# Re-pairing the expert units of a mixture-of-experts stage, with separate slots and signals for their weight loads

## The chip, the core and the metric

The kernel runs on one core of a Trainium2 chip. The metric is the device time of one execution in microseconds (us). Engines are named as the profile names them: PE multiplies matrices (PEld is its weight load), DVE, ACT and POOL work on vectors, scalars and indices, and SP here only issues transfers.

## The reference

Two trunk layers run over 128 context tokens and 256 latent tokens, 384 rows in all. Each layer mixes the tokens (Fourier, attention and recurrence heads) and then sends every row through 8 of 64 small experts and one shared expert. The change lies in the expert part:

```python
_, eidx = lax.top_k(jnp.where(emask, biased, -jnp.inf), TOP_K)        # 8 of 64 experts a row
...
hg = jnp.einsum('td,edf->tef', h, p['w_gate'])                        # (1024 x 128) an expert
hu = jnp.einsum('td,edf->tef', h, p['w_up'])                          # (1024 x 128)
act = jax.nn.silu(hg) * hu * gates[:, :, None].astype(h.dtype)
routed = jnp.einsum('tef,efd->td', act, p['w_down'])                  # (128 x 1024)
```

All is float32, so an expert's three matrices are 3 x 512 KB = 1.573 MB, and 64 experts are 100.7 MB a layer. 384 x 8 = 3072 rows of 4 KB are gathered for the experts and as many are scattered back.

## The kernel before

**Units.** The 3072 routed rows are laid into 56 units of 128 places, each unit made of two halves (windows) of 64 places (`WIN`). DVE ranks the experts by load and computes places on the chip, so shapes and instruction counts are fixed whatever the routing. The 16 experts with most rows (`WHOLE`) have a unit each; the other 48 have a half each, two experts to a unit (24 `PAIRED` units); 16 units are spare, and their 32 halves (`NXW`) take what overflows. A spare half that no expert needs is computed all the same, on whatever lies in its slot, but its three loads are skipped (`cond=e < E`, L645).

**Order.** The 56 units run in 8 turns of 7: pair, whole, pair, spare, pair, whole, spare. They ask for 2, 1, 2, 0, 2, 1, 0 loads of 1.573 MB where spares are skipped.

**Slots.** All 96 loads of a layer (64 experts, 32 spare halves) go round one ring of 7 slots (`XSLOT`): four in `slab`, one in `h_hi_slot`, two in `ring`. `loads` (L531) is the order, `load_slot` (L543) the place, and one semaphore a slot counts all three matrices of a load. SP issues the loads in that order (L655 to L661): load i waits until the second down product (`Yb`, L1158) of the unit that used load i-7 is done, then `load_owner` reads the expert's number and issues gate, up and down.

**PE, unit by unit** (L1164 to L1171): `turn_rows(n+1)` transposes the gathered rows (L1129), `turn_act(n-1)` the activations (L1150), `up(n)` makes the gate and up products (L1143, 32 matmul passes), `down(n-1)` the down products (L1158, 8 passes). `up(n)` waits for all loads of unit n, the down matrices among them:

```python
for half in range(2):
    _, full, level = expert_slot(n, half)
    pe.wait_ge(full, level(l))
```

**Beside it**, POOL gathers the rows of unit n+5 (L725) and scatters those of unit n (L732), ACT and DVE copy between the stages. The stage before it, the routing on DVE (L1691 to L1799), ends in the places and in `owner_i`, the list of experts that SP reads.

Of the kernel before, what the change touches and what calls it, by code (L numbers as in the profile page):

```python
# [18 lines left out]
ALU = mybir.AluOpType  # L19
# [3 lines left out]
P = 128  # L23
# [8 lines left out]
LAYER_DVE = 159  # L32
# [4 lines left out]
WHOLE = 16  # L37
PAIRED = 24
NXW = 32
EMPTY = 65536  # L40
NOBODY = 255
XSLOT = 7
# [107 lines left out]
def trunk_program(nc, T, CF, CM, y_prompt, y_sample, new_k, new_v, new_state):  # L150
# [22 lines left out]
    with ctx:  # L173
# [258 lines left out]
        xslot_full = [sem(f"xslot{s}_full") for s in range(XSLOT - NSLOT)]  # L432
# [91 lines left out]
        UNITS_BY_KIND = {"whole": list(range(WHOLE)), "pair": list(range(WHOLE, WHOLE + PAIRED)),  # L524
                         "spare": list(range(WHOLE + PAIRED, NUNITS))}
        order_of_units = []
        loads, loads_of_unit = [], []
        for turn in range(8):
            for kind in ("pair", "whole", "pair", "spare", "pair", "whole", "spare"):
                u = UNITS_BY_KIND[kind].pop(0)  # L530
                owners = {"whole": [u], "pair": [u, u + PAIRED], "spare": [E + u - WHOLE - PAIRED, E + u - WHOLE - PAIRED + 16]}[kind]  # L531
                loads_of_unit.append([len(loads) + i for i in range(len(owners))] * (2 if kind == "whole" else 1))
                loads += [(len(order_of_units), w) for w in owners]
                order_of_units.append(u)
        assert sorted(order_of_units) == list(range(NUNITS)) and len(loads) == E + NXW

        def slot_uses(s):
            return sum(1 for i in range(len(loads)) if i % XSLOT == s)

        slot_layer = [fix_sum[r] + 48 * slot_uses(XSLOT - NSLOT + r) for r in range(NSLOT)]  # L540

        def load_slot(i):

            s, turn = i % XSLOT, i // XSLOT
            if s < XSLOT - NSLOT:
                where = slab_slots[s] if s < 4 else h_hi_slot[:, :]
                return where, xslot_full[s], lambda l: 48 * (l * slot_uses(s) + turn + 1)
            r = s - (XSLOT - NSLOT)
            return ring[:, r, 0:3 * D], slot_full[r], lambda l: l * slot_layer[r] + fix_sum[r] + 48 * (turn + 1)

        def expert_slot(n, half):
            return load_slot(loads_of_unit[n][half])
# [63 lines left out]
        def _(sp):  # L616
# [8 lines left out]
            for l in range(DEPTH):  # L625
# [7 lines left out]
                def load_owner(i, w):  # L633

                    dst, full, _ = load_slot(i)
                    sources = (w_gate_all, w_up_all, w_down_all)
                    if w < E:
                        e = sp.value_load(owner_i[0:1, w:w + 1], min_val=0, max_val=E - 1)
                        for k, src in enumerate(sources):
                            sp.dma_start(dst[:, k * D:(k + 1) * D], src[bass.ds(e + l * E, 1)].rearrange("o p n -> (o p) n")).then_inc(full, 16)  # L640
                    else:
                        e = sp.value_load(owner_i[0:1, w:w + 1], min_val=0, max_val=NOBODY)
                        for k, src in enumerate(sources):
                            sp.dma_start(dst[:, k * D:(k + 1) * D], src[bass.ds((e & (E - 1)) + l * E, 1)].rearrange("o p n -> (o p) n"),
                                         cond=e < E).then_inc(full, 16)  # L645

# [97 lines left out]
        def _(pe):  # L744
# [21 lines left out]
            for l in range(DEPTH):  # L766
# [365 lines left out]
                def up(n):  # L1132
                    for half in range(2):
                        _, full, level = expert_slot(n, half)
                        pe.wait_ge(full, level(l))
# [3 lines left out]
                    for j in range(NJ):  # L1139
                        for half in range(2):  # L1140
                            r = slice(WIN * half, WIN * (half + 1))
                            w = expert_slot(n, half)[0][:, 0:2 * D].rearrange("p (k j f) -> p j k f", k=2, j=NJ)
                            last = mm(bk[r, 0:2 * P].rearrange("p (k f) -> p k f", k=2), xT[:, n % 2, j, r], w[:, j, :, :],  # L1143
                                      start=(j == 0), stop=(j == NJ - 1))
# [7 lines left out]
                def down(n):  # L1152
                    banks.wait_emptied(pe, "AT", 0, n)
                    for c, stage in enumerate(("Ya", "Yb")):
                        bk = banks.claim(pe, stage, 0, n)
                        for half in range(2):
                            r = slice(WIN * half, WIN * (half + 1))
                            last = mm(bk[r, :], actT[:, n % 2, r], expert_slot(n, half)[0][:, 2 * D + c * 512:2 * D + (c + 1) * 512],  # L1158
# [270 lines left out]
        def _(dve):  # L1429
# [71 lines left out]
            for l in range(DEPTH):  # L1501
# [238 lines left out]
                ts(far, ranks[:, 0:E], float(WHOLE + PAIRED), float(WIN - PAIRED * P), ALU.is_ge, ALU.mult)  # L1740
# [7 lines left out]
                tt(over_base, spans[:, 0, :], room, ALU.subtract)  # L1748
# [11 lines left out]
                ts(far, own_place, -1.0, float(P * (WHOLE + PAIRED)), ALU.mult, ALU.add)  # L1760
                after(tt(over_b[:, :, :], over_a[:, :, :], over_tiles_e(over_base), ALU.add))
# [189 lines left out]
```

## Time and profile before

| what | value |
|---|---|
| median of 3 runs | 1698.65 us (1696.57 to 1702.98) |
| span of the profiled execution | 1704.6 us |
| PE busy | 1406.1 us (82% of the span) |
| DVE, ACT, POOL busy | 671.4, 408.3, 256.3 us |
| expert units of layer 0, first to last `up` | 414.4 to 793.4 us |
| expert units of layer 1, first to last `up` | 1246.7 to 1629.4 us |

The profile gives no other time for the execution that it took than its span; it lies 0.35% above the median of the runs that were not profiled. The expert stages are 45% of it. The views used below are the page, busy time and transfer rate by stretch, instructions in order of time, and waits.

### The profile page before, as it was taken

How to read it: one execution, taken by the hardware profiler on the slowest of the kernel's cores; microseconds unless marked ns; L12 is line 12 of the kernel's file. 1: busy time of each engine (PE TensorE's matmuls, PEld its weight loads, DVE VectorE, ACT ScalarE, POOL GpSimd, SP SyncE). 2: the span in 40 equal slices, each digit the busy share in tenths (PEclk: the TensorE clock that was granted, in tenths of full speed). 3: DMA queues.
4: the chain of work that ended last, by engine and by line, in shares of the span. 5: the costliest groups of instructions: out<-in, count | busy, mean ns of one | idle time of the engine just before them, and what ended most of it. 6: DMA issues, size and time to landing. Idle time of an engine off the chain costs nothing.

```text
span 1704.6 us, 23713 instructions
## 1 busy us (share of the span) xinstructions
PE 1406.1 (82%) x8772; PEld 962.6 (56%) x8772; DVE 671.4 (39%) x1382; ACT 408.3 (24%) x788; POOL 256.3 (15%) x273
## 2 busy tenths in 40 slices
PE   4799687986999999997059996888889999999942
PEld 2598465954555555554028875676655555555521
DVE  4422767153332222222743347633523222222246
ACT  2324425021222222221013344321112122222201
POOL 1000000001322222231010000000023232322200
PEclk9799857977999999999579996699889999999975
DMA  9553202126988888885874412122469888888853
GB/s 319 206 183 118 105 31 109 50 87 233 362 305 317 328 333 324 305 332 181 340 257 173 141 70 99 41 99 99 180 252 358 333 313 307 324 294 298 328 207 154
DMA packets 126098, 378.96 MB, mean 222 GB/s; under 512 B 28224, under 2 KB 33152, under 8 KB 122784
## 3 DMA queue, kind: packets, MB, share of 16 engines
q1 hardware_dynamic: 86976, 291.31, 46.2%
q0 software_dynamic: 35552, 60.97, 10.1%
q10 hardware_dynamic: 3456, 25.17, 3.6%
q8 instruction: 71, 1.16, 0.3%
q14 instruction: 43, 0.35, 0.1%
HBM read 480.36 MB, written 64.75 MB: 320 GB/s over the span
## 4 chain that ended last, share of the span: by engine, by line
PE 71%; DVE 16%; DMA 6%; issue 4%; ACT 2%; SPq 0%; DVEq 0%; ACTq 0%; POOLq 0%
PE bank L1143 25%; PE bank L1158 11%; PE bank L1129 7%; PE bank L1050 5%; PE bank L771 4%; PE bank L772 4%; PE bank L773 4%; DVE aT L1843 4%; DMA ring<-in_w_ada 3%; DVE aT L1580 1%; PE bank L1066 1%; DMA ring<-in_w_in 1%; PE bank L790 1%; PE bank L1114 1%; PE bank L976 1%
## 5 line engine op out<-in xcount | busy, mean ns | idle before, releaser
L1143 PE MATMUL bank<-slab,xT 128*64 128x256 f32 x2112 | 301.5, 396 | 20.6 <-issue 20.5
L1143 PEld LDWEIGHTS bank<-slab,xT 128*64 128x64 f32 x2112 | 180.6, 142 | 104.2 <-issue 38.2
L732 POOL DMA_INDIRECT sums_scratch<-h,row_table x112 | 112.8, 1007 | 538.6 <-PE bank L1129 438.4
L1826 DVE TENSOR_TENSOR work<-work,bank 128x128 f32<-128x128 f32 x112 | 32.3, 288 | 399.1 <-ACT work L1405 399.1
L1143 PE MATMUL bank<-ring,xT 128*64 128x256 f32 x960 | 152.7, 392 | 9.6 <-issue 9.6
L1158 PE MATMUL bank<-slab,work 128*64 128x512 f32 x528 | 147.3, 592 | 1.5 <-DVE work L1832 1.5
L1405 ACT ACTIVATE work<-bank 128x128 f32<-128x128 f32 x112 | 31.1, 278 | 457.5 <-PE bank L1143 457.5
L1815 DVE COPY h<-bank 128x512 f32<-128x512 f32 x112 | 77.5, 692 | 127.0 <-PE bank L1158 127.0
L1143 PEld LDWEIGHTS bank<-ring,xT 128*64 128x64 f32 x960 | 90.1, 140 | 44.8 <-issue 14.8
L1143 PE MATMUL bank<-h_hi_slot,xT 128*64 128x256 f32 x512 | 108.5, 396 | 6.4 <-issue 6.4
L1492 DVE TENSOR_TENSOR w_lo<-ring,w_hi 128x2048 fp32r<-128x2048 f32 x24 | 55.0, 2292 | 122.3 <-ACT w_hi L1229 122.3
L1129 PEld LDWEIGHTS bank<-consts,big 128*128 128x128 f32 x544 | 60.8, 145 | 68.3 <-issue 51.7
L1809 DVE COPY xT<-bank 128x512 f32<-128x512 f32 x112 | 77.5, 692 | 54.7 <-PE bank L1129 54.5
L1392 ACT ACTIVATE xT<-bank 128x512 f32<-128x512 f32 x112 | 67.1, 599 | 114.6 <-PE bank L1129 114.6
L1129 PE MATMUL bank<-consts,big 128*128 128x128 f32 x544 | 77.7, 288 | 16.0 <-DMA big<-rows_scratch,token_table 16.0
L1050 PE MATMUL bank<-big,ring 128*128 128x384 f32 x256 | 84.9, 488 | 0.0
L1179 PE MATMUL bank<-consts,aT 128*128 128x128 f32 x48 | 11.8, 428 | 88.4 <-DVEq L1846 88.4
L1398 ACT ACTIVATE h<-bank 128x512 f32<-128x512 f32 x112 | 67.0, 598 | 68.5 <-PE bank L1158 68.5
L725 POOL DMA_INDIRECT big<-rows_scratch,token_table x68 | 69.1, 1017 | 90.5 <-DVE token_table L1799 64.8
L1050 PEld LDWEIGHTS bank<-big,ring 128*128 128x128 f32 x256 | 80.1, 314 | 3.7 <-DVE mod L1464 0.2
L790 PE MATMUL bank<-ring,scond_wide 128*32 128x512 f32 x384 | 56.4, 724 | 29.8 <-DMA ring<-in_w_ada 29.8
L1229 ACT ACTIVATE w_hi<-ring 128x2048 fp32r<-128x2048 f32 x24 | 46.0, 1916 | 142.6 <-PE bank L773 87.6
(334 smaller groups left out, 2324.9 us busy)
## 6 DMA issues: line engine op xcount, KB each, us to landing
slab<-in_w_gate SPq DMA_DIRECT2D x112, 512.0 KB
slab<-in_w_up SPq DMA_DIRECT2D x112, 512.0 KB
slab<-in_w_down SPq DMA_DIRECT2D x112, 512.0 KB
ring<-in_w_ada SPq DMA_DIRECT2D x24, 2048.0 KB
ring<-in_w_gate SPq DMA_DIRECT2D x52, 512.0 KB
ring<-in_w_up SPq DMA_DIRECT2D x52, 512.0 KB
ring<-in_w_down SPq DMA_DIRECT2D x52, 512.0 KB
slab<-sums_scratch ACTq DMA_DIRECT2D x24, 1024.0 KB, 11.5
```

Source lines behind the costliest of these rows:

```text
L725: pool.indirect_dma_start(x_slots[n % XBUF], None, rows_dram, bass.IndirectOffsetOnAxis(ap=token_table[:, u:u + 1], axis=0), bounds_check= ...
L732: pool.indirect_dma_start(sums_dram, bass.IndirectOffsetOnAxis(ap=row_table[:, u:u + 1], axis=0), y_rows[:, n % 3, :], None, bounds_check= ...
L771: mm(out, a[0], b[0], start=start, stop=False)
L772: mm(out, a[0], b[1], start=False, stop=False)
L773: return mm(out, a[1], b[0], start=False, stop=stop)
L790: last = mm(bk[GROUP * ji:GROUP * (ji + 1), :], scond_wide[:, 4 * half + ji, :], w[:, ji, c * 512:(c + 1) * 512], start=(half == 0), stop= ...
L1050: last = mm(bk[:, 0:TOK], w[:, c, j:D:NJ], mixT[:, 4 * half + c, :], start=(half == 0 and c == 0), stop=(half == 1 and c == 3))
L1129: last = tr(bk[:, j * P:(j + 1) * P], x_slots[n % XBUF][:, (4 * half + j) * P:(4 * half + j + 1) * P], ident)
L1143: last = mm(bk[r, 0:2 * P].rearrange("p (k f) -> p k f", k=2), xT[:, n % 2, j, r], w[:, j, :, :], start=(j == 0), stop=(j == NJ - 1))
L1158: last = mm(bk[r, :], actT[:, n % 2, r], expert_slot(n, half)[0][:, 2 * D + c * 512:2 * D + (c + 1) * 512], start=True, stop=True)
L1809: banks.emptied(copy(xT[:, n % 2, 4:8, :].rearrange("p j s -> p (j s)"), bk[:, :]), "XTb")
L1815: banks.emptied(copy(y_rows[:, n % 3, 512:1024], bk[:, :]), "Yb")
```

## The change

- Units: 11 whole, 37 single, 8 pairs (56 as before). A single is one expert's half and a spare half of its own; a pair is two experts. `NXW` goes from 32 to 37 spare halves.
- Order: 8 turns of 7, namely single, whole or single, single, pair, single, whole or single, single: 1, 1, 1, 2, 1, 1, 1 loads where spares are skipped.
- Slots: the 64 own loads go round five slots (`slab`, `h_hi_slot`), the 37 spare loads round the two of `ring`.
- Signals: gate and up of a slot have one semaphore, down another. `up(n)` waits for the first, `down(n)` for the second. SP issues gate and up into a slot once the up products (`GU`) of its last user are done, and down once its second down product (`Yb`) is.
- Routing on DVE: overflow places are worked out for the new layout, with four instructions fewer a layer.

```diff
...
-WHOLE = 16
-PAIRED = 24
-NXW = 32
+WHOLE = 11
+SINGLE = 37
+PAIRED = 8
+NXW = SINGLE
...
-XSLOT = 7
+OWN_SLOTS = 5
...
-            for kind in ("pair", "whole", "pair", "spare", "pair", "whole", "spare"):
...
+            kinds = ["single", "whole", "single", "pair", "single", "whole" if turn in (1, 4, 6) else "single", "single"]
+            for kind in kinds:
+                n, u = len(order_of_units), UNITS_BY_KIND[kind].pop(0)
+                first = ("own", len(own_loads))
+                own_loads.append((n, u))
+                second = first
+                if kind == "single":
+                    second = ("spare", len(spare_loads))
+                    spare_loads.append((n, E + u - WHOLE))
+                elif kind == "pair":
+                    second = ("own", len(own_loads))
+                    own_loads.append((n, u + PAIRED))
+                loads_of_unit.append((first, second))
                 order_of_units.append(u)
...
+        def load_slot(kind, i):
+
+            if kind == "own":
+                s = i % OWN_SLOTS
+                return (slab_slots[s] if s < 4 else h_hi_slot[:, :]), own_up_in[s], own_down_in[s], i // OWN_SLOTS
+            s = i % NSLOT
+            return ring[:, s, 0:3 * D], spare_up_in[s], spare_down_in[s], i // NSLOT
...
+                def load_part(kind, i, parts):
+
+                    dst, up_in, down_in, _ = load_slot(kind, i)
...
+                    for k in parts:
+                        to = dst[:, k * D:(k + 1) * D]
+                        full = down_in if k == 2 else up_in
...
-                for i, (n, w) in enumerate(loads):
-                    if i >= XSLOT:
-                        banks.read(sp, "Yb", 0, loads[i - XSLOT][0])
-                    elif i >= XSLOT - NSLOT:
-                        slot_released(sp, l, NFIX + i - (XSLOT - NSLOT))
-                    load_owner(i, w)
+                steps = []
+                for kind, loads, slots in (("own", own_loads, OWN_SLOTS), ("spare", spare_loads, NSLOT)):
+                    for i, (n, w) in enumerate(loads):
+                        if i < slots:
+                            steps.append((-2, 2 * n + (kind == "spare"), kind, i, (0, 1), None))
+                            steps.append((-1, 2 * n + (kind == "spare"), kind, i, (2,), None))
+                        else:
+                            m = loads[i - slots][0]
+                            steps.append((2 * m, 2 * n, kind, i, (0, 1), m))
+                            steps.append((2 * m + 3, 2 * n, kind, i, (2,), m))
+                steps.sort(key=lambda x: x[:2])
...
                 def up(n):
-                    for half in range(2):
-                        _, full, level = expert_slot(n, half)
-                        pe.wait_ge(full, level(l))
+                    for kind, i in sorted(set(loads_of_unit[n])):
+                        up_loaded(pe, l, kind, i)
...
                 def down(n):
+                    for kind, i in sorted(set(loads_of_unit[n])):
+                        down_loaded(pe, l, kind, i)
...
-                ts(far, own_place, -1.0, float(P * (WHOLE + PAIRED)), ALU.mult, ALU.add)
-                after(tt(over_b[:, :, :], over_a[:, :, :], over_tiles_e(over_base), ALU.add))
-                after(stt(far, over_base, float(P), far, ALU.mult, ALU.add))
-                after(ts(place[:, :, :], over_b[:, :, :], 16.0, float(WIN - 16 * P), ALU.is_ge, ALU.mult))
-                after(stt(over_b[:, :, :], over_a[:, :, :], float(WIN), place[:, :, :], ALU.mult, ALU.add))
-                tt(place[:, :, :], count, over_tiles_e(room), ALU.is_ge)
-                after(tt(over_b[:, :, :], over_b[:, :, :], over_tiles_e(far), ALU.add))
+                after(stt(far, over_base, float(P), own_place, ALU.mult, ALU.subtract))
+                after(stt(over_b[:, :, :], over_a[:, :, :], float(WIN), over_tiles_e(far), ALU.mult, ALU.add))
+                after(tt(place[:, :, :], count, over_tiles_e(room), ALU.is_ge))
...
```

How instructions move, at the three places of which the prediction speaks. A name in brackets is what the instruction waits for: `bank2_full` tells that `GU` of a unit is done, `bank5_full` that `Yb` is.

On SP, where the first slots of the expert stage come free for a second time, before: each load waits for `Yb` and brings all three matrices; those into `ring` ahead of it are a spare half's.

```order
L644 DMA ring<-in_w_gate 128x1024
L644 DMA ring<-in_w_up 128x1024
L644 DMA ring<-in_w_down 128x1024
L638 TENSOR_LOAD owner_i [waits bank5_full]
L638 ISA x2
L640 ISA
L640 DMA slab<-in_w_gate 128x1024
L640 DMA slab<-in_w_up 128x1024
L640 DMA slab<-in_w_down 128x1024
L638 TENSOR_LOAD owner_i [waits bank5_full]
```

On SP at the same place now: gate and up of an own load wait for `GU`, the down matrices of an own load and of a spare one follow behind `Yb`, and a spare load's gate comes next.

```order
L662 TENSOR_LOAD owner_i [waits bank2_full]
L662 ISA x2
L668 ISA
L668 DMA slab<-in_w_gate 128x1024
L668 DMA slab<-in_w_up 128x1024
L668 DMA slab<-in_w_down 128x1024 [waits bank5_full]
L670 DMA ring<-in_w_down 128x1024 [waits bank5_full]
L662 TENSOR_LOAD owner_i [waits bank2_full]
L662 ISA x2
L670 REGISTER_ALU
L670 ISA
L670 DMA ring<-in_w_gate 128x1024
```

A load is thus split in two pieces, each behind its own wait.

On PE, unit 1 of the stage (a whole expert) and the down products of unit 0, before; `xslot2_full` is the arrival of all three matrices.

```order
L1143 MATMUL bank2<-slab,xT 64x256 [waits bank1_empty,bank0_empty,bank2_empty,xslot2_full]
L1143 MATMUL bank2<-slab,xT 64x256 x15
L1158 MATMUL bank4<-slab,work 64x512 [waits bank4_empty,bank3_empty]
L1158 MATMUL bank4<-slab,work 64x512
L1158 MATMUL bank5<-slab,work 64x512 [waits bank5_empty]
```

On PE at the same place now; unit 0 is a single, so that its two halves come from `slab` and `ring`.

```order
L1184 MATMUL bank2<-slab,xT 64x256 [waits bank1_empty,bank2_empty,bank0_empty,own1_up_in]
L1184 MATMUL bank2<-slab,xT 64x256 x15
L1201 MATMUL bank4<-slab,work 64x512 [waits bank3_empty,bank4_empty,spare0_down_in,own0_down_in]
L1201 MATMUL bank4<-ring,work 64x512
L1201 MATMUL bank5<-slab,work 64x512 [waits bank5_empty]
L1201 MATMUL bank5<-ring,work 64x512
```

The wait for the down matrices has moved from the up products to the down products, and is one or two semaphores there.

On DVE in the routing, before, from the last step on room to the list of experts that SP reads:

```order
L1758 TENSOR_SCALAR norm_t<-norm_t 128x64
L1760 TENSOR_SCALAR norm_t<-norm_t 128x64 [waits bank7_empty]
L1761 TENSOR_TENSOR work<-work 128x192
L1762 SCALAR_TENSOR_TENSOR norm_t<-work,norm_t 128x64 [waits dve_order]
L1763 TENSOR_SCALAR work<-work 128x192 [waits dve_order]
L1764 SCALAR_TENSOR_TENSOR work<-work 128x192 [waits dve_order]
L1765 TENSOR_TENSOR work<-bank6,norm_t 128x192 [waits dve_order]
L1766 TENSOR_TENSOR work<-work,norm_t 128x192
L1767 TENSOR_TENSOR work<-work 128x192 [waits dve_order]
L1768 SCALAR_TENSOR_TENSOR work<-bank6,work 128x192 [waits dve_order]
L1770 TENSOR_SCALAR owner_i<-bank7 1x96 [waits bank7_full]
```

On DVE at the same place now:

```order
L1801 TENSOR_SCALAR norm_t<-norm_t 128x64
L1803 SCALAR_TENSOR_TENSOR norm_t<-work,norm_t 128x64 [waits bank7_empty]
L1804 SCALAR_TENSOR_TENSOR work<-work,norm_t 128x192 [waits dve_order]
L1805 TENSOR_TENSOR work<-bank6,norm_t 128x192 [waits dve_order]
L1806 TENSOR_TENSOR work<-work 128x192 [waits dve_order]
L1807 SCALAR_TENSOR_TENSOR work<-bank6,work 128x192 [waits dve_order]
L1809 TENSOR_SCALAR owner_i<-bank7 1x101 [waits bank7_full]
```

Four instructions between the two ends are gone.

## Rows read from the trace of the kernel before

**Rows 1.** Page, the chain that ended last, by line.

```profile
PE bank L1143 25%; PE bank L1158 11%; PE bank L1129 7%; PE bank L1050 5%; PE bank L771 4%; PE bank L772 4%; PE bank L773 4%; DVE aT L1843 4%; DMA ring<-in_w_ada 3%; DVE aT L1580 1%; PE bank L1066 1%; DMA ring<-in_w_in 1%; PE bank L790 1%; PE bank L1114 1%; PE bank L976 1%
```

**Rows 2.** Both expert stages: stretch, length, busy by engine, clock, DMA share, GB/s.

```profile
414.40:793.40 379.00, 360.78 (x2680) 212.65 (x2679) 107.24 (x227) 79.96 (x163) 104.13 (x103) 0.98 0.83 307
1246.70:1629.40 382.70, 364.40 (x2680) 214.98 (x2679) 107.25 (x227) 79.96 (x163) 104.55 (x103) 0.97 0.83 304
```

**Rows 3.** PE in order of time: start, length, matmuls; full pace, layer 1.

```profile
1320.70 3.67 PE L1143 MATMUL bank<-ring,xT 128*64 128x256 f32 x32
...
1327.15 3.67 PE L1143 MATMUL bank<-slab,xT 128*64 128x256 f32 x32
```

**Rows 4.** PE in order of time: first, waiting and last units, idle in brackets.

```profile
414.44 4.02 PE L1143 MATMUL bank<-slab,xT 128*64 128x256 f32 x32
419.52 3.67 PE L1143 MATMUL bank<-slab,xT 128*64 128x256 f32 x32
...
793.43 0.43 PE L1143 MATMUL bank<-slab,xT 128*64 128x256 f32 x1
...
1252.08 3.67 PE L1143 MATMUL bank<-slab,xT 128*64 128x256 f32 x32
...
1306.18 5.28 PE L1143 MATMUL bank<-slab,xT 128*64 128x256 f32 x32 [2.35 <-issue]
...
1356.03 0.40 PE L1143 MATMUL bank<-ring,xT 128*64 128x256 f32 x1 [3.00 <-issue]
...
1629.45 0.43 PE L1143 MATMUL bank<-slab,xT 128*64 128x256 f32 x1
```

**Rows 5.** PE's waits in the stage of layer 1, then 0: us, times, longest.

```profile
PE bank L1143 <- issue: 18.3, 8, 3.6
...
PE bank L1143 <- issue: 18.2, 7, 3.5
```

**Rows 6.** SP's issues in order of time, layer 1: start, length.

```profile
1271.36 0.08 SPq L644 DMA_DIRECT2D slab<-in_w_gate  x1
...
1277.65 0.34 SPq L640 DMA_DIRECT2D ring<-in_w_gate  x1
...
1291.47 0.38 SPq L640 DMA_DIRECT2D slab<-in_w_down  x1
```

**Rows 7.** Short stretches of the stage in layer 1, columns as in rows 2.

```profile
1254.00:1259.00 5.00, 5.00 (x39) 2.74 (x36) 1.45 (x3) 1.48 (x3) 0.00 (x0) 1.00 0.00 0
1290.00:1300.00 10.00, 10.00 (x84) 6.26 (x84) 5.26 (x10) 2.08 (x4) 4.02 (x4) 1.00 1.03 412
1570.00:1575.00 5.00, 5.00 (x39) 2.77 (x35) 0.98 (x2) 1.26 (x3) 1.16 (x2) 1.00 0.35 113
1330.00:1345.00 15.00, 15.00 (x114) 8.36 (x110) 4.03 (x9) 3.59 (x8) 4.05 (x5) 1.00 1.03 390
...
1270.00:1306.00 36.00, 33.83 (x256) 20.25 (x254) 16.45 (x31) 8.14 (x17) 11.99 (x12) 1.00 0.95 365
```

**Rows 8.** Page, SP's DMA queue: packets, MB, share of the engines' time.

```profile
q1 hardware_dynamic: 86976, 291.31, 46.2%
```

**Rows 9.** Scatter and one kind of gather: count, median us to landing.

```profile
sums_scratch<-h,row_table POOLq DMA_INDIRECT x112, 7.4
big<-rows_scratch,token_table POOLq DMA_INDIRECT x68, 7.9
```

**Rows 10.** Routing of layer 1 in order of time, DVE and then PE.

```profile
1215.69 0.18 DVE L1758 TENSOR_SCALAR norm_t<-norm_t 128x64 f32<-128x64 f32 x1
...
1218.55 0.23 DVE L1770 TENSOR_SCALAR owner_i<-bank 1x96 int32<-1x96 f32 x1
...
1221.43 8.43 PE L1114 MATMUL bank<-aT,work 128*128 128x512 f32 x12 [4.84 <-DVE work L1784]
```

**Rows 11.** Costliest groups, the down products; then one PEld wait of up.

```profile
L1158 PE MATMUL bank<-slab,work 128*64 128x512 f32 x528 | 147.3, 592 | 1.5 <-DVE work L1832 1.5
...
1252.08 3.22 PEld L1143 LDWEIGHTS bank<-slab,xT 128*64 128x64 f32 x32 [0.17 <-issue]
```

More of the change, by code:

```diff
@@ L31 @@
 BASE = 8
-LAYER_DVE = 159
+LAYER_DVE = 157
 NSLOT = 2
@@ L431, in trunk_program @@
         shared_in = sem("shared_in")
-        xslot_full = [sem(f"xslot{s}_full") for s in range(XSLOT - NSLOT)]
+        own_up_in = [sem(f"own{s}_up_in") for s in range(OWN_SLOTS)]
+        own_down_in = [sem(f"own{s}_down_in") for s in range(OWN_SLOTS)]
+        spare_up_in = [sem(f"spare{s}_up_in") for s in range(NSLOT)]
+        spare_down_in = [sem(f"spare{s}_down_in") for s in range(NSLOT)]
         ids_ready = sem("ids_ready")
@@ L523, in trunk_program @@
             landed.append(fix_sum[b % NSLOT])
-        UNITS_BY_KIND = {"whole": list(range(WHOLE)), "pair": list(range(WHOLE, WHOLE + PAIRED)),
-                         "spare": list(range(WHOLE + PAIRED, NUNITS))}
+        UNITS_BY_KIND = {"whole": list(range(WHOLE)), "single": list(range(WHOLE, WHOLE + SINGLE)),
+                         "pair": list(range(WHOLE + SINGLE, NUNITS))}
         order_of_units = []
-        loads, loads_of_unit = [], []
+        own_loads, spare_loads = [], []
+        loads_of_unit = []
@@ L535, in trunk_program @@
[L535 to L549, printed above, removed]
+            kinds = ["single", "whole", "single", "pair", "single", "whole" if turn in (1, 4, 6) else "single", "single"]
@@ new lines, in trunk_program, with slot_uses @@
+        assert sorted(order_of_units) == list(range(NUNITS)) and len(own_loads) == E and len(spare_loads) == NXW
+        def slot_uses(kind, s):
+            n, slots = (len(own_loads), OWN_SLOTS) if kind == "own" else (len(spare_loads), NSLOT)
+            return sum(1 for i in range(n) if i % slots == s)
+        slot_layer = fix_sum
+        def load_slot(kind, i):
[4 more added lines that the diff above has]
+            return ring[:, s, 0:3 * D], spare_up_in[s], spare_down_in[s], i // NSLOT
@@ L551, in expert_slot, with up_loaded, down_loaded @@
+        def up_loaded(eng, l, kind, i):
+            _, up_in, _, turn = load_slot(kind, i)
+            eng.wait_ge(up_in, 32 * (l * slot_uses(kind, i % (OWN_SLOTS if kind == "own" else NSLOT)) + turn + 1))
+        def down_loaded(eng, l, kind, i):
+            _, _, down_in, turn = load_slot(kind, i)
+            eng.wait_ge(down_in, 16 * (l * slot_uses(kind, i % (OWN_SLOTS if kind == "own" else NSLOT)) + turn + 1))
         def expert_slot(n, half):
-            return load_slot(loads_of_unit[n][half])
+            return load_slot(*loads_of_unit[n][half])[0]
@@ L649, in _ @@
                 banks.wait_emptied(sp, "owner")
[L650 to L655 removed]
+                steps = []
[4 more added lines that the diff above has]
+                            steps.append((-1, 2 * n + (kind == "spare"), kind, i, (2,), None))
+                        else:
+                            m = loads[i - slots][0]
+                            steps.append((2 * m, 2 * n, kind, i, (0, 1), m))
+                            steps.append((2 * m + 3, 2 * n, kind, i, (2,), m))
+                steps.sort(key=lambda x: x[:2])
+                for _, _, kind, i, parts, m in steps:
+                    if m is None:
+                        if kind == "spare" and 0 in parts:
+                            slot_released(sp, l, NFIX + i)
+                    elif 0 in parts:
+                        banks.read(sp, "GU", 0, m)
+                    else:
+                        banks.read(sp, "Yb", 0, m)
+                    load_part(kind, i, parts)
             banks.enter("final")
```

34 lines of the change are left out of this document (15 added, 19 removed).

## The prediction

> **What bounds the kernel now.** I read the chain that ended last, then both expert stages, then their units in order of time, then the short stretches around a wait. The up and down products of the experts are its two longest entries, 25% and 11% [rows 1]: the expert stages (379.0 and 382.7 us) decide. In them PE is busy 95%, at a granted clock of 0.97 to 0.98, and the DMA engines 0.83 of the time at 304 to 307 GB/s [rows 2]. Neither is full, so the two are out of step.
>
> At full pace a unit takes 1327.15 - 1320.70 = 6.45 us [rows 3]; two more units follow at 6.45. From the first `up` to the last there are 55 steps. With the short first one (5.1 and 5.4 us, no down products yet) and a last one of 5.6 us (no rows left to turn), a stage without a wait takes 5.1 + 53 x 6.453 + 5.6 = 352.7 us in layer 0 and 353.0 in layer 1. It takes 379.0 and 382.7 [rows 4]. **Lost: 26.3 and 29.7 us, together 56.0 us.**
>
> The loss is regular. The units that start late are units 9, 16, 23, 30, 37, 44 and 51 in both layers, always the third of a turn, its second pair; two of them are shown, 49.85 us apart, where seven units at full pace take 45.2 [rows 4]. PE is idle 2.35 to 3.6 us before such a unit, 18.3 and 18.2 us a stage [rows 5]. The page calls it "issue", as it names no releaser, but `up` waits there for its loads. The other 19.5 us follow the idle time: the unit that waited runs in part at the lower clock level, 1.2 instead of 2.4 GHz (5.28 us for its products instead of 3.67, [rows 4]).
>
> Why there: before that unit the order asks for 2 + 1 + 2 loads in three units, after a spare unit that asks for none. The five loads of unit 9's burst are issued from 1277.65 to 1291.85 [rows 6] and due at 1306.18 - 2.35 = 1303.8. That is 26.1 us for 5 x 1.573 = 7.86 MB and, at 25.2 MB of gathered and scattered rows per 361 us, another 1.8 MB: 371 GB/s. The stretch around it moved 365 [rows 7]. At other times the engines stand still: 0.00 busy at 1254 to 1259, 0.35 at 1570 to 1575 [rows 7]. A turn on average needs 8 x 1.573 + 3.15 = 15.7 MB in 45.2 us, 348 GB/s, and with rows among them the engines have moved 390 over 15 us and 412 over 10 [rows 7]. So the average fits and the burst does not.
>
> **The change, part by part.** *The order.* Still eight loads a turn, but no four neighbouring units ask for more than five, in 25.8 us (before: five in 19.4). This takes the burst away, not bytes.
>
> *The slots and signals.* Before, a load was issued after `Yb` of the unit seven loads back, skipped spares counted too. Now gate and up of an own load are issued when the up products of the unit five own loads back are done, four or five units ahead: at least 4 x 6.453 - 3.7 = 22.1 us before they are due. The down part is issued about 6 us later and is due about 10 us later, since `down(n)` runs behind `up(n+1)`. Gate and up alone are 1.05 MB of a load's 1.57, so `up` no longer waits for the last third. Over the 22.1 us before a pair four loads at most arrive with their rows: 6.3 + 1.5 = 7.8 MB, 355 GB/s, under the 390 seen. I therefore take **all 56.0 us** as gained and keep half of it as the other end, for landings that still come late once a turn. What is late next is PE itself: POOL has a gather out 7.9 us after its issue and a scatter after 7.4 [rows 9], with five units (32 us) and three units (19 us) to do it in.
>
> *More bytes.* With 11 whole experts instead of 16, experts 12 to 16 by load need a spare half if they have over 64 rows. By the reference's routing of these inputs two have in layer 0 and three in layer 1; before, none had to. SP's queue confirms the latter: 291.31 MB [rows 8] are the fixed weight blocks, constants and final outputs, some 90 MB by their shapes, and 128 expert loads (201.3 MB), no more. So 5 x 1.573 = 7.9 MB are added, at the head of each stage (spare halves are filled from the first on). The first seven slots then hold 11.0 MB, and 28 us pass from the list of experts (1218.55, [rows 10]) to the first `up` (1246.7, [rows 2]), 10.9 MB at 390. What is left are down parts, not due for another 10 us. Over a stage, 67 loads and rows make 130.6 MB, 119.6 after the first `up`, in 353 us: 339 GB/s. Cost 0; were the transfers the limit, 7.9 MB at 305 GB/s [rows 2], 26 us.
>
> *SP.* 37 spare halves instead of 32, two waits per load instead of one. Five own loads with all their waits took 14.2 us [rows 6], so eight take 22.7 of a turn's 45.2; a skipped transfer takes 0.08 [rows 6]. Waits on `GU(m)`, `GU(m+1)`, `Yb(m)` come in the order in which PE reaches them, so none queues behind a later one. Cost 0.
>
> *PE's waits.* `down` gets one or two more semaphores. Down products today start with 1.5 us of idle time in 528 of them, with two waits each; the gap before `up`, with five, is 0.17 us [rows 11]. Between 0 and 112 x 0.17 = 19 us; I take 0, as the down row is the nearer one and SP's signal is long there.
>
> *DVE.* From L1758 to L1770 the routing takes 2.86 us [rows 10]; with four instructions fewer, by the steps between their neighbours (0.10, 0.38, 0.30, 0.38, and 0.10 back for a wait that is now not overlapped), 1.0 us less. PE waits for this chain (4.84 us before the shared expert's down products, [rows 10]), and SP's first load too: 2 x 1.0 = **2 us** gained.
>
> **Sum:** 1704.6 - 56.0 - 2.0 = 1646.6 us for the profiled execution. Its span is 0.35% above the median of the runs, so 1646.6 x 1698.65 / 1704.6 = **1641 us**.
>
> **A rule weighed.** The stretches above moved 390 and 412 GB/s [rows 7]. The Trainium skill ("DMA: Bandwidth & Descriptors", section "Where 436 GB/s comes from") says that for transfers between HBM and SBUF the HBM side binds, at about 358 GB/s a core. The trace disagrees over 10 to 15 us; no run here shows a whole stage. By that figure a turn's 15.7 MB would take 43.9 us, still within 45.2, and the five loads of four units 27.0 us against 25.8, so a late landing a turn as in the second case below.
>
> **The rivals.** *Half stays* (14%). The rate in a long full stretch is nearer 365 than 390 [rows 7]. Then 9.7 MB for five loads take 26.5 us against 25.8, the unit behind the pair is some 1 us late in each turn, and the lower clock follows it: about half of today's 4.3 us a turn. 1704.6 - 28 - 2 = 1675, as median 1669. For it: need and rate are within 5% of each other. Against: the leads of 22 us.
>
> *The bytes count* (5%), the slower side. If 305 GB/s is what gathers, scatters and loads together can sustain [rows 2], the stage is as long as its bytes, smoothing gives nothing and the 7.9 MB cost 26 us: 1728, as median 1723. It decides once the sustained rate is below 339 GB/s. Against: the idle stretches and 390 [rows 7].
>
> *It does not do what it says* (7%). The page names no releaser for the late units. If something else than arriving weights holds them, or the skipped loads' signals come late to the 37 singles, the same time is lost elsewhere: 1703, as median 1697.
>
> **How the numbers follow.** The forecast has 74%; within it, PE's added waits and clock levels that fall otherwise give 1630 to 1652. The range to hold 8 in 10 takes in the better part of "half stays": 1630 to 1672. A measurement of this kernel can tell about 0.5% (8.5 us) from no change. Faster by more: 74 + 14 = 88%; within: 7%; slower: 5%.
>
> **What would show it.** Right: 55 steps of 6.45 us with no unit 2 us late, granted clock 1.00 through the stages, DMA share near 0.9 at about 340 GB/s with no stretch near 0, SP's queue at 299 MB, first loads 1 us earlier. Wrong: idle time before the up products of the unit behind a pair (the rate), before down products (down parts late, or the added semaphores), before transposes L1129 (gathers pushed out by the fuller queue), or SP's issues without waits in front of them (SP is the limit).

## The result, and the profile after

The median went from 1698.96 us (1696.57 to 1702.98) to **1671.82 us** (1667.95 to 1673.40): ratio 0.9848, 95% interval 0.9809 to 0.9886, 27 us less. The forecast was 1641, so less than half of the 58 us came.

The chain of the kernel after, by line, answers to [rows 1]; `up` is now L1184, `down` L1201.

```profile
PE bank L1184 21%; PE bank L1201 10%; PE bank L1171 6%; PE bank L1092 5%; PE bank L813 4%; PE bank L814 4%; PE bank L815 4%; DVE aT L1882 4%; DMA ring<-in_w_ada 3%; DMA h_hi_slot<-in_w_up 3%; DMA slab<-in_w_up 3%; DVE aT L1623 1%; DMA slab<-in_w_down 1%; PE bank L1108 1%; DMA ring<-in_w_in 1%
```

Loads of `up` parts stand in it with 6%, which they did not before. Both stages of the kernel after, then an earlier and a later stretch of each (columns as in [rows 2]):

```profile
412.97:777.47 364.50, 355.86 (x2681) 208.12 (x2680) 107.20 (x227) 79.84 (x163) 104.11 (x103) 0.99 0.90 326
1228.97:1592.29 363.32, 355.78 (x2680) 208.25 (x2679) 107.22 (x227) 79.84 (x163) 104.56 (x103) 0.99 0.92 331
430.00:590.00 160.00, 159.41 (x1215) 93.35 (x1213) 52.32 (x108) 36.23 (x74) 50.82 (x50) 1.00 0.94 347
590.00:770.00 180.00, 171.96 (x1288) 100.80 (x1286) 48.84 (x105) 38.58 (x79) 50.31 (x51) 0.99 0.90 320
1246.00:1410.00 164.00, 161.42 (x1225) 93.86 (x1225) 52.62 (x109) 36.55 (x76) 51.23 (x50) 1.00 0.97 351
1410.00:1585.00 175.00, 170.04 (x1276) 100.50 (x1274) 48.57 (x104) 38.32 (x79) 50.31 (x50) 0.99 0.90 323
```

Against the 352.8 us without a wait the stages lose 11.7 and 10.5 us, where they lost 26.2 and 29.9. That is 33.9 us less in the profiled executions, and 36.4 in their spans (1704.6 to 1668.2). The medians differ by only 27: the run of the profile after took 1670.65 us, 2.4 more than its span, so a typical run of the kernel before has a span near 1696, and its profiled execution was some 8 us above that.

The loss has another shape. Counted from 0, no unit of layer 0 is late up to unit 23; then units 24, 25, 29 to 32, 38, 39, 45 and 52 are: the pairs (24, 31, 38, 45, 52), which need two loads, and units next to them. In layer 1 the first late unit is unit 22. The engines move less in the later stretch (320 against 347 GB/s) although weights are waited for. PE in order of time in the kernel after: a late pair, unit 31 of layer 0, then two units at full pace in layer 1, for [rows 3] and [rows 4].

```profile
600.45 3.67 PE L1184 MATMUL bank<-slab,xT 128*64 128x256 f32 x32
...
616.26 5.33 PE L1184 MATMUL bank<-slab,xT 128*64 128x256 f32 x32 [2.56 <-issue]
...
1438.72 0.43 PE L1184 MATMUL bank<-slab,xT 128*64 128x256 f32 x1
...
1445.17 3.67 PE L1184 MATMUL bank<-slab,xT 128*64 128x256 f32 x32
```

Full pace is still 6.45 us a unit. PE's waits in the stage of layer 1, then of layer 0, for [rows 5]:

```profile
PE bank L1184 <- issue: 5.8, 5, 2.0
PE bank L1201 <- DMA slab<-in_w_down: 0.8, 1, 0.8
PE bank L1184 <- DMA slab<-in_w_up: 0.5, 1, 0.5
PE bank L1184 <- DMA h_hi_slot<-in_w_up: 0.4, 1, 0.4
...
PE bank L1184 <- issue: 7.5, 5, 2.6
PE bank L1184 <- DMA slab<-in_w_up: 0.8, 1, 0.8
PE bank L1201 <- DMA slab<-in_w_down: 0.2, 1, 0.2
```

Here some rows name the loads, though most still say "issue". The page gives how long they take (SP's queue for [rows 8], then median us from issue to landing):

```profile
q1 hardware_dynamic: 89136, 299.18, 49.5%
...
slab<-in_w_gate SPq DMA_DIRECT2D x104, 512.0 KB, 5.4
slab<-in_w_up SPq DMA_DIRECT2D x104, 512.0 KB, 19.0
slab<-in_w_down SPq DMA_DIRECT2D x104, 512.0 KB, 20.5
```

Gate and up share a semaphore, so "gate" is the first 16 of its 32 increments and "up" the last. The second half of the increments takes 14 us longer than the first. PE waits for that last part: the second load of the pair in unit 31 has its `up` part issued at 594.14, the last of its increments comes at 616.17, and the products start at 616.26. The trace records every increment; here are three down parts of the kernel after, which have a semaphore of their own, and one of the run e1_flip below, us after the issue:

```
after    603.56: 3.3 3.4 3.4 3.5 3.6 4.1 4.1 4.2 4.7 4.8 5.4  9.4 16.6 20.2 20.4 20.6
after    614.61: 3.9 3.9 4.0 4.0 4.2 4.2 4.3 4.5 4.5 4.9 6.6  8.7 15.1 19.1 19.4 20.1
after    631.39: 4.7 4.8 5.1 5.1 5.1 5.2 5.5 5.6 6.0 6.1 6.5  6.9 13.0 17.0 17.3 18.0
e1_flip  609.44: 4.0 4.0 4.1 4.1 4.3 4.4 4.4 4.4 4.4 4.5 4.5  4.6  5.4  5.7  6.3  7.5
```

In the kernel after, twelve sixteenths are there after 7 to 9 us, the last four after 13 to 21. The Trainium skill ("DMA: Bandwidth & Descriptors", section "Why a DMA increments its semaphore by 16 and not by 1") says that each of up to 16 engines posts its own increment when its share has landed; the lines above are then four engines that run some 15 us behind the other twelve.

### The profile page after: what moved, and what is told of

Read it like the earlier page. It is cut to its first block, busy times and chain, and to the rows that moved or that the text cites. A ratio compares the mean times of both kernels' runs of the same rounds, so it can differ in the third digit from the quotient of the medians.

```text
span 1668.2 us, 23905 instructions
## 1 busy us (share of the span) xinstructions
PE 1389.0 (83%) x8772; PEld 948.1 (57%) x8772; DVE 669.1 (40%) x1374; ACT 407.8 (24%) x788; POOL 256.3 (15%) x273
## 3 DMA queue, kind: packets, MB, share of 16 engines
q1 hardware_dynamic: 89136, 299.18, 49.5%
## 4 chain that ended last, share of the span: by engine, by line
PE 64%; DVE 16%; DMA 13%; issue 2%; ACT 2%; SPq 1%; DVEq 0%; POOL 0%; POOLq 0%; ACTq 0%
PE bank L1184 21%; PE bank L1201 10%; PE bank L1171 6%; PE bank L1092 5%; PE bank L813 4%; PE bank L814 4%; PE bank L815 4%; DVE aT L1882 4%; DMA ring<-in_w_ada 3%; DMA h_hi_slot<-in_w_up 3%; DMA slab<-in_w_up 3%; DVE aT L1623 1%; DMA slab<-in_w_down 1%; PE bank L1108 1%; DMA ring<-in_w_in 1%
## 5 line engine op out<-in xcount | busy, mean ns | idle before, releaser
L1184 PE MATMUL bank<-slab,xT 128*64 128x256 f32 x1888 | 357.2, 386 | 12.3 <-issue 11.0
L1184 PEld LDWEIGHTS bank<-slab,xT 128*64 128x64 f32 x1888 | 209.4, 138 | 121.2 <-issue 28.9
L1184 PE MATMUL bank<-ring,xT 128*64 128x256 f32 x1184 | 273.1, 384 | 0.0
L1201 PE MATMUL bank<-slab,work 128*64 128x512 f32 x472 | 180.8, 593 | 2.9 <-DVE work L1871 1.9
L1184 PEld LDWEIGHTS bank<-ring,xT 128*64 128x64 f32 x1184 | 156.9, 137 | 0.0
L1201 PE MATMUL bank<-ring,work 128*64 128x512 f32 x296 | 139.4, 593 | 0.0
L1184 PE MATMUL bank<-h_hi_slot,xT 128*64 128x256 f32 x512 | 89.7, 386 | 2.9 <-issue 2.4
L1201 PEld LDWEIGHTS bank<-slab,work 128*64 128x64 f32 x472 | 52.7, 137 | 69.0 <-issue 54.2
## 6 DMA issues: line engine op xcount, KB each, us to landing
slab<-sums_scratch ACTq DMA_DIRECT2D x24, 1024.0 KB, 11.7
```

## The experiments

**Theory: uneven DMA engines.** A unit's rows are gathered into 128 places, one per partition, and scattered from them, 4 KB a row. By the reference's routing a single expert has 31 to 64 rows in its own half, from place 0 on, and nearly all leave 64 to 127 empty. If places belong to engines, a few engines carry nearly all rows of the 37 singles beside their sixteenth of every load. **Rivals:** the rate of all engines together is short (as in the prediction); the added loads cost; the new order or the signals cost.

All runs in one table. Rows: those of the fullest engine in a stage (layer 0, 1), counted from the reference's routing and each kernel's places, by the map that the last two runs speak for. "Up" is the median landing of an `up` part (- where the page gives none), "lost" a stage's time from its first `up` to its last, less 352.8.

```
run              rows      up us   lost us      us       ratio to before
after            413, 407  19.0    11.7, 10.5   1671.8   0.9848 (0.9809 to 0.9886)
e2_nospare       413, 407  19.0    11.1, 10.1   1667.8   0.9837 (0.9804 to 0.9870)
e9_rotate32      413, 407  19.2    11.1,  9.3   1667.6   0.9819 (0.9754 to 0.9884)
e7_flip5         376, 376  16.8     7.0,  4.9   1661.1   0.9790 (0.9757 to 0.9822)
e8_flipall       369, 371  17.6     3.3,  3.5   1658.3   0.9783 (0.9751 to 0.9815)
e10_rotate16     368, 369  18.4     1.7,  5.6   1657.1   0.9770 (0.9704 to 0.9836)
e6_oldpairs      320, 320   7.9    -0.4,  0.8   1648.4   0.9715 (0.9683 to 0.9746)
e5_nospare_flip  288, 288   6.8     0.3,  0.2   1647.9   0.9715 (0.9685 to 0.9745)
e1_flip          272, 272   7.1     0.3,  2.6   1653.4   0.9763 (0.9725 to 0.9801)
e3_before_split  320, 320    -      4.5,  4.2   1659.7   0.9794 (0.9757 to 0.9832)
e4_joint         413, 407  10.9    29.0, 29.8   1705.9   1.0050 (1.0028 to 1.0073)
```

**Every second single in the upper half (e1_flip).** Units of rank 30 and more keep their expert in places 64 to 127.

```
+FLIP = 30
...
-loads_of_unit.append((first, second))
+loads_of_unit.append((first, second) if u < FLIP or kind == "whole" else (second, first))
...
-ts(far, ranks[:, 0:E], float(NUNITS), float(WIN - PAIRED * P), ALU.is_ge, ALU.mult)
+ts(extra, ranks[:, 0:E], float(FLIP), float(WIN), ALU.is_ge, ALU.mult)
+after(ts(far, ranks[:, 0:E], float(NUNITS), float(-WIN - PAIRED * P), ALU.is_ge, ALU.mult))
...
+after(tt(far, far, extra, ALU.add))
```

Singles of rank 11 to 29 and 30 to 47 also alternate in the order, and the two halves of a pair change places too.

> The changed kernel, but every second single keeps its expert's rows in places 64 to 127 and its spare half in places 0 to 63. Bytes, order, slots and signals stay. Theory C (uneven DMA engines): rows are gathered and scattered by partition, and with 37 singles filled from place 0 the four engines that serve partitions 0 to 31 carry 10.2 MB of a layer's transfers instead of 8.9 before and 8.1 on average; at 159 ns for 4 KB that is 394 to 398 us, as long as the stage with its head. Alternating brings the fullest engine to 9.0 to 9.1 MB (348 to 352 us), under the 353 of PE: the remaining 22 us of waits go, 1648 to 1654 us. Theory A (all engines together sustain only some 335 GB/s): bytes are the same, 1668 to 1676. Theory D (the pair's loads are issued too late): 1668 to 1676.

Measured: 1653.4 us, with the same 299.18 MB. Both stages, and the landing of an `up` part:

```profile
410.20:763.34 353.14, 353.14 (x2681) 204.22 (x2680) 107.30 (x227) 79.71 (x163) 103.81 (x103) 1.00 0.92 336
1216.20:1571.60 355.40, 353.00 (x2680) 204.74 (x2679) 107.29 (x227) 79.71 (x163) 104.28 (x103) 1.00 0.92 338
```

```profile
slab<-in_w_up SPq DMA_DIRECT2D x104, 512.0 KB, 7.1
```

The same bytes in the same slots now arrive in time. So the rate of all engines together was not short, and neither the order of the kinds nor the signals held the units up. That singles with many and with few rows also alternate here is set apart by e10_rotate16 below, which leaves the order as it is and loses 7.3 us where the changed kernel loses 22.2.

**No spare half loaded (e2_nospare).** 16 whole and 32 single instead of 11 and 37, so that no expert overflows.

```
-WHOLE = 11
-SINGLE = 37
+WHOLE = 16
+SINGLE = 32
...
-kinds = ["single", "whole", "single", "pair", "single", "whole" if turn in (1, 4, 6) else "single", "single"]
+kinds = ["single", "whole", "single", "pair", "single", "whole", "single"]
```

> The changed kernel with 16 whole, 32 single and 8 pair units, so that no spare half is needed by these inputs and 7.9 MB less is loaded; order as even as in the changed kernel. Theory A (rate of all engines): 7.9 MB at 335 GB/s, the remaining 22 us go, about 1650. Theory C (uneven engines): the fullest engine still has 9.96 MB a layer (387 us), 8 and 11 us less than now: 1653 to 1662. Theory D (late issue at the pair): the spare loads come at the head only and never bind, 1668 to 1674.

Measured: 1667.8 us with 7.9 MB less. The late units stay. The intervals of its ratio and of the changed kernel's overlap: the added bytes cost nothing that shows here. That is 0.2 us off the expectation for a late issue and well outside the other two. The theory's 1653 to 1662 took what an engine moves in a whole stage for its limit. By that measure this run and e7_flip5 below are equal, 9.6 to 9.7 MB on the fullest engine, and they lose 21.2 and 11.9 us. The added loads are moved at the head of a stage, where no unit of the changed kernel is late.

**The kernel before with signals apart (e3_before_split).** Units, order and slots of before; each slot gets one semaphore for gate and up, one for down.

```
-xslot_full = [sem(f"xslot{s}_full") for s in range(XSLOT - NSLOT)]
+x_up_in = [sem(f"x{s}_up_in") for s in range(XSLOT)]
+x_down_in = [sem(f"x{s}_down_in") for s in range(XSLOT)]
...
-.then_inc(full, 16)
+.then_inc(x_down_in[s] if k == 2 else x_up_in[s], 16)
```

> The kernel before with one part of the change alone: gate and up of a load have a semaphore of their own, down another; up waits for the first, down for the second. Units, order, slots and the moment of issue stay. If the burst is the cause of the loss before, the second pair's gate and up come about 1.3 to 2 us sooner than its down part, so that a wait of 2.4 to 3.6 us shrinks to 1 to 2 and the lower clock after it comes less often: 1678 to 1690. If the burst's bytes alone set it: 1695 to 1700.

Measured: 1659.7 us, **faster than the whole change** and outside both expectations, of which the better ended at 1678. The loss falls from 56 to 8.7 us by this alone; what is left is still mostly at the third unit of a turn, 0.3 to 1.0 us each.

**The changed kernel with `up` waiting for the down part too (e4_joint).**

```
 def up(n):
     for kind, i in sorted(set(loads_of_unit[n])):
         up_loaded(pe, l, kind, i)
+        down_loaded(pe, l, kind, i)
```

> The changed kernel with one part undone: up waits for the down part of its loads too. Order, slots and issue stay. A down part is issued some 6 us after its gate and up and lands 20 us later, but is then wanted 10 us sooner: if the separate signal carries the gain, this is at 1695 us or slower; if the even order and the slots carry it, 1668 to 1680.

Measured: 1705.9 us, slower than the kernel before. Both stages:

```profile
413.06:794.90 381.84, 360.31 (x2680) 216.09 (x2680) 106.81 (x226) 79.80 (x163) 103.80 (x103) 0.98 0.85 310
1247.60:1630.30 382.70, 361.93 (x2682) 217.94 (x2682) 107.52 (x227) 79.84 (x163) 104.28 (x103) 0.97 0.86 315
```

The evened order is all there, and without the separate wait the kernel gains nothing. The late units are others than before: in layer 0 units 6, 13, 20, 27, 41 and 48, the last of a turn, and a few more; 10.2 us of the waits there are put down to the down part. In this kernel the down part is also issued later than gate and up, and the engines are uneven, so the run does not show that an even order is worth nothing by itself. It shows that what the change gained hangs on the signals.

**Both cures together (e5_nospare_flip).** The units of e2_nospare, turned over as in e1_flip with FLIP = 32.

```
-WHOLE = 11
-SINGLE = 37
+WHOLE = 16
+SINGLE = 32
...
+FLIP = 32
...
```

> The changed kernel's slots, signals and split issue with 16 whole, 32 single and 8 paired units, so that no spare half is loaded, and with 16 of the 32 singles keeping their expert in places 64 to 127. By the reference's routing the fullest of the 16 DMA engines then carries 320 rows of eight partitions, 8.9 MB in a stage, against 10.2 MB in the changed kernel and 9.1 MB in the run with every second single turned over. Theory (uneven DMA engines): 1647 to 1655, the two stages within 3 us of the 352.8 us that products alone take, median landing of an up part at 7 us or less. Rival (the five added loads are what costs): the same time as the run with every second single turned over cannot come about, it must be lower by 10 us or more, 1643 or less. Rival (the mix of 11 whole and 37 singles evens the requests): the pairs come as often here, but two units in seven are whole, so the kernel is 1660 or slower.

Measured: 1647.9 us. The stages are at the time of the products, and PE waits for nothing in them:

```profile
413.10:766.17 353.07, 353.07 (x2681) 204.17 (x2680) 107.12 (x227) 79.71 (x163) 103.79 (x103) 1.00 0.91 330
1222.10:1575.14 353.04, 353.04 (x2680) 204.15 (x2679) 107.13 (x227) 79.71 (x163) 104.26 (x103) 1.00 0.91 330
```

**The re-pairing alone taken back (e6_oldpairs).** Pairs, wholes and spare pairs of the kernel before in its order, with the routing instructions that go with them; slots, signals and issue of the changed one.

```
-WHOLE = 11
-SINGLE = 37
-PAIRED = 8
+WHOLE = 16
+PAIRED = 24
...
-kinds = ["single", "whole", "single", "pair", "single", "whole" if turn in (1, 4, 6) else "single", "single"]
+for kind in ("pair", "whole", "pair", "spare", "pair", "whole", "spare"):
```

> The units, their order and their places are those of the kernel before (pair, whole, pair, spare, pair, whole, spare; 16 whole, 24 pairs, 16 spare pairs); slots, signals and issue are those of the changed kernel: five own and two spare slots, gate and up apart from down, gate and up issued when the up products of the unit that held the slot are done. So the re-pairing alone is taken back. Theory (uneven DMA engines): the fullest engine carries 320 rows, 8.9 MB a stage, so late units do not heap up in the second half of a stage; what is lost is a short wait a turn at the second pair at most: 1648 to 1660, faster than the changed kernel by 12 us or more. Prediction on record (the even order takes the burst away): the pair behind pair and whole comes late in each turn again, 1660 to 1675, no faster than the changed kernel.

Measured: 1648.4 us, 0.9715: with e5_nospare_flip the fastest of all, and 23 us ahead of the changed kernel. Stages:

```profile
412.15:764.53 352.38, 352.38 (x2680) 203.87 (x2679) 107.14 (x227) 79.92 (x164) 104.13 (x104) 1.00 0.91 330
1218.24:1571.85 353.61, 353.61 (x2681) 204.42 (x2680) 107.15 (x227) 79.82 (x163) 104.38 (x103) 1.00 0.90 329
```

The burst of five loads in three units is back and no unit waits for it. **The re-pairing is the part of the change that costs.**

**One single in seven turned over (e7_flip5).** FLIP = 43, with the five spread over the order, otherwise as e1_flip.

> The changed kernel with 5 of its 37 singles, one in seven, keeping their expert in places 64 to 127, nothing else changed but two routing instructions more on VectorE. The fullest DMA engine then carries some 408 rows, between the 448 of the changed kernel (1671.8) and the 304 to 320 of the run with every second single turned over (1653.4). Theory (uneven DMA engines): a time between these two, 1655 to 1665, with the first late units later in the stage than in the changed kernel. Rival (turning over helps by something that is there or not, as another order of routing): 1651 to 1655, or 1670 to 1674, one of the two ends.

Measured: 1661.1 us, between the two ends as the theory asked, with the first late unit behind the head of the stage at unit 31 (layer 0) and 38 (layer 1) instead of 24 and 22.

**All singles turned over (e8_flipall).** FLIP = 11, and `over_base` without its `WIN / P`.

> The changed kernel with all 37 singles, and the first of each pair, in places 64 to 127 instead of 0 to 63 (spare halves in 0 to 63), and two routing instructions more on VectorE. Nothing is evened out: by the reference's routing the fullest DMA engine carries 434 rows of eight partitions in layer 0 and 447 in layer 1 (407 to 448 at four engines in the changed kernel), now those of partitions 64 to 95 and not 0 to 31. Theory (uneven DMA engines): as slow as the changed kernel, 1664 to 1676, late units from about the 22nd of a stage on, median landing of an up part above 14 us. Rival (the runs with singles turned over gained by the upper places themselves, or by the two routing instructions and where they put other work): 1655 or less, as these runs.

Measured: 1658.3 us, outside both expectations. Loads land as late as the theory said (17.6 us) and units are late from unit 29 on, but only 3.3 and 3.5 us are lost a stage. So the theory, or the count of rows, was not right as it stood. The counts quoted up to here (448, 408, 434, 447, 304) took an engine to serve eight neighbouring places. By another map, where engine e serves places 4e to 4e+3 and those 32 further on, and engines 8 to 15 the upper half likewise, the rows are those of the table, and e8_flipall stands with 369 and 371 just under e7_flip5. Two runs tell the maps apart.

**Places of odd units turned by 32 and by 16 (e9_rotate32, e10_rotate16).**

```
+after(ts(slot_i[:, 0, :], slot_i[:, 0, :], 2, 32, ALU.arith_shift_right, ALU.bitwise_and))
+after(tt(slot_i[:, 1, :], slot_i[:, 1, :], slot_i[:, 0, :], ALU.bitwise_xor))
```

With 3 and 16 in place of 2 and 32 in e10_rotate16.

> The changed kernel with the places of every second unit turned by 32 within their halves (place xor 32 for units of odd number), by two routing instructions on VectorE; units, order, bytes, slots and signals as in the changed kernel. Two maps of places onto the 16 DMA engines are told apart. If an engine serves eight neighbouring places, the fullest engine goes from 448 rows a stage to 400 and the time to that of the run with 5 singles turned over (408 rows) or a little less: 1655 to 1663. If, as the Trainium skill (DMA: Bandwidth & Descriptors, section The descriptor swizzle) has it, engine e serves places 4e to 4e+3 and those 32 further on, nothing changes on any engine (413 and 407 rows): 1668 to 1676, up parts landing after 17 us or more. Uneven engines not the cause: no change either.

> As the run with places turned by 32, but by 16 (place xor 16 for units of odd number, the same two instructions). If an engine serves eight neighbouring places, the fullest engine keeps 448 rows, and the second and fourth get fuller: 1668 to 1676. If engine e serves places 4e to 4e+3 and those 32 further on, the fullest engine goes from 413 to 368 rows, those of the run with all singles turned over (369 to 371, 1658.3 us): 1654 to 1662. Uneven engines not the cause: 1668 to 1676.

Measured: 1667.6 us, landings at 19.2 us; and 1657.1 us. The first is 0.4 us below the range that the second map gave, and 4.6 above the 1655 to 1663 of the first map; the other is inside the 1654 to 1662 of the second map. Turning by 32, which evens out blocks of eight, changes nothing that shows against the changed kernel. Turning by 16, which leaves such blocks as full as they were, takes the same two instructions and is 10.5 us faster than turning by 32 (1653.4 to 1662.1 against 1666.4 to 1669.0). Its landings, 18.4 us, are hardly earlier; but a pair's second load has a lead of only about 20 us in the changed kernel, so that a step of this size can decide whether a unit is late. The page of the Trainium skill "DMA: Bandwidth & Descriptors", section "The descriptor swizzle", gives this second map for a transfer to 128 partitions, and these gathers and scatters agree with it rather than with blocks of eight.

The map also accounts for the number of late sixteenths. In the second quarter of the stage of layer 0 (90 to 180 us after its start) the singles have 48 to 53 rows, so places 32 to 52 are filled: engines 0 to 5. The median of the 16 down parts there has six late increments (12.3 to 21.2 us, the others by 7.6). In the second half they have 48 down to 34, engines 0 to 3 and then fewer, and the median of 28 down parts has three to four.

## Why the prediction was wrong, point by point

- **The slots and signals: missed.** "7.8 MB, 355 GB/s, under the 390 seen" weighed a rate of all 16 engines against a need that is not shared evenly. Loads that were to land within a lead of "at least 22.1 us" took 19.0 us in the median and up to 23.6 (an `up` part), and the least lead was shorter than that: SP issues the gate of a pair's second load some 2 us after the up products that it waits for, 19.2 to 20.3 us before the pair is due. With 413 rows the fullest engine has 413 x 2 x 4.1 KB = 3.4 MB beside a sixteenth of 66 loads, 6.5 MB: 9.9 MB, where the mean is 8.1. With these slots and signals next to nothing is lost up to 320 rows (8.9 MB), some 7 us in both stages together at 370, and 22 at 413. All 56.0 us were taken; the profiled execution gave back 33.9. The leads covered the first 22 to 24 units and were then used up. With the engines evened out (e1_flip, e5_nospare_flip) the step holds: a loss of 3 and 0.5 us.
- **The order: missed.** It was to take the burst away, but with the signals apart the burst costs nothing: e6_oldpairs has it and loses 0.4 us. On top of the signals, re-pairing brought only the uneven rows. Whether the even order helps where `up` waits for all three matrices is not shown: e4_joint loses 58.8 us, but at other units and for other reasons too.
- **More bytes: right**, 299.18 MB as worked out, cost 0 in this kernel: e2_nospare gains 0.1% with intervals that overlap. In e1_flip one added load does cost: unit 6 of layer 1 holds the third of the experts that need a spare half there, its gate and up are issued at 1245.52 and 1245.95, 8 us before the unit is due, and it starts 2.5 us late. e5_nospare_flip is 5.5 us ahead of e1_flip, with intervals that overlap.
- **SP and PE's waits: right** but for the lead above. With all waits in place the stages of e5_nospare_flip and e6_oldpairs run in 352.4 to 353.6 us.
- **DVE: right.** From L1801 to L1809, before L1758 to L1770 [rows 10], the routing takes 1199.88 - 1198.08 = 1.80 us instead of 2.86, and PE waits 3.77 instead of 4.84:

```profile
1198.08 0.18 DVE L1801 TENSOR_SCALAR norm_t<-norm_t 128x64 f32<-128x64 f32 x1
...
1199.88 0.24 DVE L1809 TENSOR_SCALAR owner_i<-bank 1x101 int32<-1x101 f32 x1
```

```profile
1202.75 7.08 PE L1156 MATMUL bank<-aT,work 128*128 128x512 f32 x12 [3.77 <-DVE work L1823]
```

- **The sum.** 1646.6 us for the profiled execution without waits was right: e6_oldpairs has a span of 1647.2, e1_flip of 1647.9, and e5_nospare_flip of 1650.8 in the slowest of its four executions. Scaling it down to 1641 was not: those kernels take 1648 to 1653 us. The 8 us by which the profiled execution was above the runs shown lay, as far as the medians tell, in its waits, and a floor without waits does not shrink with them.
- **Half stays (1669)** came near in time and not in mechanism: it had one late unit in every turn, behind the pair, by a rate of 365 GB/s for all engines. In the trace the first 22 to 24 units of a stage are not late, then it is mostly the pair itself, and e1_flip has only the one late unit with the same bytes. So it is luck that the range of 1630 to 1672, stretched for this rival, just holds the 1671.8.
- **A reading.** PE is idle 0.8 to 3.6 us before the late units of the kernel before, not 2.35 to 3.6; the sums of 18.3 and 18.2 us [rows 5] hold.
- **The bytes count (1723): excluded** by e1_flip, which moves the same bytes without the loss. **It does not do what it says: excluded** too: e3_before_split gains by the signals alone, and e1_flip has the 37 singles with their skipped loads and no late unit but that one.
- **The rule weighed.** The slices of e1_flip's page, 41.2 us each, show 350 GB/s and more in several and 393 in one:

```profile
GB/s 320 221 158 155 109 4 84 109 79 278 333 358 350 350 351 341 351 348 175 329 277 167 131 87 103 42 103 102 80 344 393 364 349 351 344 337 340 302 225 147
```

The 358 GB/s of the Trainium skill ("DMA: Bandwidth & Descriptors", section "Where 436 GB/s comes from") did not hold these transfers back over 41 us. By an estimate from that figure five loads in four units would have come late once a turn; e5_nospare_flip has no late unit.

Where the time went: by the ratios, signals apart bring 2.1% (35 us), own slots and the earlier issue another 0.8% (13 us), and the re-pairing gives 1.3% (23 us) back.

## What to carry to other kernels

A sum of bytes over a sum of engines is a bound only where every engine has its share. With gathers or scatters into partly filled tiles, count rows per engine from the places that are filled, and add the even share of the plain loads; here a load had landed when the fullest engines had done their share. The count is to be made for the stretch that is late and not for the whole stage, as e2_nospare shows. The sign in this trace was a transfer whose last four increments came long after the others while the total rate fell. And before a change with three parts is kept, each part should be run without the others: here one of them cost half of what the other two brought.

## What was not expected of the hardware

Loads issued by SP land late because of rows that POOL gathers and scatters: a 512 KB load whose first twelve sixteenths need 7 to 9 us had its last at 18 to 21 us, in engines that are 90% busy on average. Turning the places of every second unit by 16 partitions, two small DVE instructions, made the kernel 10.5 us faster than turning them by 32, which took nothing that shows. What stays open: whether the engine itself or the partitions that it serves take the time, as no run here parts the two; between 368 and 376 rows (e7, e8, e10) the order of the losses is not told by the fullest engine alone, and single executions differ by as much; and the late unit of e1_flip, for which an earlier issue of spare loads was not tried.
